# A decoder layer on one core: scores issued earlier, gMLP mixing by pairs of tiles, final roots by groups, and eighteen products that nobody reads

## The chip, the cores and the metric

The kernel runs on one core of one Trainium2 chip. The metric is the device time of one execution in microseconds (us). The kernel before took 1341.56 us, the median of 3 runs (1340.74 to 1343.69). A change of 0.2% of that is 2.7 us.

## The reference, cut to what matters

One decoder layer on a sequence of 1024 tokens with 1024 channels, all in 32-bit floats:

```python
h = rms_norm(x, norm1_g)
q, k, v, z, ga, gg = split(h @ w_in)
a = sliding_window_sink_attention(q, k, v, sinks) @ w_attn_branch     # window 128, 8 heads, 2 kv heads
# gMLP branch: z = gelu(z); u, v = halves of z (512 wide each)
v = layer_norm(v, ln_g, ln_b)                       # over the 512 channels of a position
mixed = einsum("gqp,bcpgd->bcqgd", w_s * causal, v) + b_s    # 8 groups of 64 channels, chunks of 128 positions
g = (u * mixed) @ w_gmlp_branch
x = x + (sigmoid(ga) * a + sigmoid(gg) * g) @ w_out
x = x + hierarchical_moe(rms_norm(x, norm2_g))      # 32 experts, two per token
out = rms_norm(x, final_norm_g)
```

The mixing matrices w_s (128 x 128, one for each of 8 groups) are the same for all eight chunks of 128 positions.

## The kernel before, in words

The 1024 tokens are eight tiles of 128. The five engines run programs written out by hand that meet at semaphores; each engine, and each engine's queue of DMAs, takes its instructions strictly in program order. For products TensorE works in pieces: a weight slab of 128 x 2048 numbers is loaded into `raw` or `arena` by SyncE, split by ScalarE into a rounded part `whi` (L427, `split_hi`) and by VectorE into a remainder `wlo` (L434, `split_lo`), and each product of activations and weights is three matmuls (L446 to L448) with 512 columns. The activations are split in the same way, half a tile at a time (`stage_half`: `sth` at L860, `stl` at L1114). There are 6 slots for split slabs, 3 slots for raw ones up to the experts and 6 from there. A raw slot is loaded again once both parts have been made, and a split slot is written again once TensorE is through with its slab.

The stages come one after the other, each over all eight tiles (`over_tiles`: tiles 0 and 1, a loop over tiles 2 to 5, then tiles 6 and 7; the lists `between` and `before_last` are run after tile 0, after tile 1 and ahead of tile 6):

- Stage A projects q, k and v.
- Stage B (92 to 264 us) does attention, and between its steps the projection to z in eight parts (`z_part(0)` to `z_part(7)`), each six matmuls. For the four pairs of heads j there are: the scores (`scores(j)`, L1561), on VectorE the mask, the maximum and its scaling (`maxima(j)`, L1175, L1178, L1181), on ScalarE the exponentials (L910), on TensorE the transposes (`turn_p(j)`, L1569), on VectorE their copy (`keep_pT(j)`, L1189), and on TensorE the product with v (`values(j)`, L1578). `maxima(j)` writes a buffer shared with pair j - 2 and waits until `turn_p(j - 2)` has read it. Tiles 0, 1 and 6 also split slabs 6, 7 and 8 (`slabs_of_b`), right behind `maxima(1)` on VectorE and behind the first exponentials on ScalarE.
- Stage C runs four times (C0 to C3): a gate projection of 24 matmuls (L446 to L448) in two halves, the transposes of a branch's output between the halves (L1645), and the branch's own projection of 12 matmuls. ScalarE and VectorE split the transposed output (`bth` L954, `btl` L1250), and the second projection waits for both. C0 (264 to 350 us) also does the gMLP: ScalarE takes the GELU of a tile's z (L944), VectorE the layer norm (`ln_stats` L1227 and L1229, `ln_apply` L1234 to L1238, with the root from GpSimd between), TensorE eight products of 64 columns with w_s (L1654), and VectorE adds the bias and multiplies by u (L1263, L1270). VectorE's last step of a tile is the gating (L1276). C0 splits slab 9 in tile 0, slab 10 after tile 0, slab 11 after tile 1, slab 12 ahead of tile 6.
- Stage O is the output projection with the router. Ahead of the experts `keep_busy` issues bf16 products of 512 columns that nobody reads: 10, and then 38.
- The experts (709 to 1300 us): each is one step of 24 matmuls (gate), 24 (up) and the 24 of the expert before it (down), with six slabs of 1 MB to be loaded and split, and rows gathered and scattered by GpSimd. The next expert's rows are transposed at the end of a step (`turn_xs`, L1764), and are split by ScalarE and VectorE before the next step may begin.
- At the end the eight result tiles are read back, squared (ScalarE, L1092), GpSimd makes the root (L693 and L695, `inverse_root`), VectorE scales (L1480), and SyncE stores.

## Time and profile before

| | us |
|---|---|
| median of 3 runs | 1341.56 (1340.74 to 1343.69) |
| the profiled execution's own time | 1343.52 |
| its span | 1341.6 |
| TensorE (PE) busy | 1243.6 (93%) |
| VectorE (DVE) busy | 888.3 (66%) |
| ScalarE (ACT) busy | 707.1 (53%) |
| GpSimd (POOL) busy | 197.0 (15%) |

Busy shares are averages over stages with different limits. A matmul's recorded duration includes the filling of the array and overlaps the next one, so the pace of TensorE is read from one start to the next. An idle time stands in brackets behind a row, with what ended it. The granted clock (PEclk) is 1.00 at 2.4 GHz and 0.50 at 1.2 GHz.

### The profile page before, as it was taken

Reading aid. Unit: us, or ns where it says so; the run is one execution under the profiler, and the core shown is the slowest. Engines: PE = TensorE matmul, PEld = TensorE weight load, DVE = VectorE, ACT = ScalarE, POOL = GpSimd, SP = SyncE. Lnnn points to the kernel's source line nnn. Section 1 sums busy time; section 2 is a strip of 40 time slices with the busy share of each in tenths; the row PEclk is TensorE's granted clock in tenths of the full one; section 3 lists DMA queues with packets and bytes.
Section 4 is the critical chain, followed back from the end, with each engine's and each line's share of the span. In section 5 each row is a group of like instructions: output and inputs, shape, how many; then the busy total and the mean of one; then the engine's idle time right before and its main releaser. Section 6 shows DMA issues by size and latency. Waiting matters only on the chain.

```text
span 1341.6 us, 17927 instructions
## 1 busy us (share of the span) xinstructions
PE 1243.6 (93%) x6063; PEld 1016.9 (76%) x6065; DVE 888.3 (66%) x1018; ACT 707.1 (53%) x818; POOL 197.0 (15%) x242
## 2 busy tenths in 40 slices
PE   6999999999999999999968999999999999999990
PEld 5876787788887878788846888887777877787770
DVE  5446556586434444365545999888888888888863
ACT  4434333443323322242325877777777777777843
POOL 3200000000110001012240121111111111111114
PEclk9999999999999999999978999999999999999995
DMA  9260113265636464636355999999999999999947
GB/s 323 84 208 36 72 45 112 83 237 182 224 100 210 157 220 125 235 134 244 117 220 199 362 362 388 375 362 354 368 372 365 362 356 365 358 363 361 368 135 260
DMA packets 85360, 328.78 MB, mean 245 GB/s; under 512 B 13466, under 2 KB 14650, under 8 KB 60705
## 3 DMA queue, kind: packets, MB, share of 16 engines
q1 hardware_dynamic: 69536, 299.47, 60.3%
q0 software_dynamic: 15456, 28.21, 8.3%
q8 instruction: 46, 0.75, 0.2%
q14 instruction: 34, 0.27, 0.1%
q10 hardware_dynamic: 288, 0.07, 0.0%
HBM read 286.52 MB, written 57.95 MB: 257 GB/s over the span
## 4 chain that ended last, share of the span: by engine, by line
PE 43%; issue 2%; DMA 2%; DVEq 1%; POOL 1%; ACT 1%; DVE 1%; POOLq 0%; SPq 0%; ACTq 0%
PE pA L446 13%; PE pA L448 13%; PE pA L447 13%; PE pX L1764 2%; PE p L1779 1%; DMA acc_d<-xgt 1%; DMA raw<-acc_d 1%; DVEq L1303 0%; POOL hrstd L695 0%; DMA xgt<-h_d,xgt 0%; PE p L1705 0%; DVEq L1314 0%; DMA table_d<-xgt 0%; PE p L1697 0%; DVE xgt L1375 0%
## 5 line engine op out<-in xcount | busy, mean ns | idle before, releaser
L446 PE MATMUL pA<-whi,sth 128*128 128x512 f32 (+1 forms) x1152 | 467.4, 406 | 34.9 <-issue 25.3
L448 PE MATMUL pA<-whi,stl 128*128 128x512 f32 (+1 forms) x1152 | 446.3, 387 | 0.0
L447 PE MATMUL pA<-wlo,sth 128*128 128x512 f32 (+1 forms) x1152 | 444.2, 386 | 0.0
L434 DVE TENSOR_TENSOR wlo<-raw,whi 128x2048 fp32r<-128x2048 f32 x120 | 273.6, 2288 | 41.9 <-ACT whi L427 31.2
L446 PEld LDWEIGHTS pA<-whi,sth 128*128 128x128 f32 x1152 | 218.6, 190 | 89.6 <-issue 47.5
L427 ACT ACTIVATE whi<-raw 128x2048 fp32r<-128x2048 f32 x120 | 229.1, 1916 | 48.9 <-DMA raw<-in_expert_w_down_dram 30.3
L447 PEld LDWEIGHTS pA<-wlo,sth 128*128 128x128 f32 x1152 | 218.7, 190 | 44.4 <-issue 5.7
L448 PEld LDWEIGHTS pA<-whi,stl 128*128 128x128 f32 x1152 | 217.8, 189 | 45.5
L434 DVE TENSOR_TENSOR wlo<-arena,whi 128x2048 fp32r<-128x2048 f32 x95 | 217.0, 2289 | 52.4 <-ACT whi L427 49.4
L427 ACT ACTIVATE whi<-arena 128x2048 fp32r<-128x2048 f32 x95 | 182.4, 1922 | 64.3 <-DMA arena<-in_expert_w_up_dram 47.0
L860 ACT ACTIVATE sth<-xgt 128x512 fp32r<-128x512 f32 (+1 forms) x96 | 60.2, 630 | 175.0 <-PE pA L448 151.9
L1114 DVE TENSOR_TENSOR stl<-xgt,sth 128x512 fp32r<-128x512 f32 x96 | 66.3, 695 | 123.2 <-ACT sth L860 122.4
L446 PE MATMUL pA<-whi,bth 128*128 128x512 f32 x320 | 128.1, 400 | 4.0 <-DVE btl L1423 2.0
L448 PE MATMUL pA<-whi,btl 128*128 128x512 f32 x320 | 124.7, 390 | 0.0
L447 PE MATMUL pA<-wlo,bth 128*128 128x512 f32 x320 | 124.7, 390 | 0.0
L798 POOL DMA_INDIRECT acc_d<-xgt x31 | 63.3, 2041 | 258.0 <-ACT xgt L1041 258.0
L790 POOL DMA_INDIRECT xgt<-h_d,xgt x32 | 37.8, 1182 | 247.2 <-PE pX L1764 223.9
L446 PEld LDWEIGHTS pA<-whi,bth 128*128 128x128 f32 x320 | 60.2, 188 | 15.7 <-issue 2.5
L910 ACT ACTIVATE arena<-arena,nmax 128x256 f32<-128x256 f32 x64 | 32.0, 501 | 72.6 <-DVE nmax L1181 72.6
L448 PEld LDWEIGHTS pA<-whi,btl 128*128 128x128 f32 x320 | 60.1, 188 | 12.7
L447 PEld LDWEIGHTS pA<-wlo,bth 128*128 128x128 f32 x320 | 60.2, 188 | 11.1
L954 ACT CAST bth<-pX 128x512 fp32r<-128x512 f32 x16 | 9.4, 587 | 73.4 <-PE pX L1645 58.9
(199 smaller groups left out, 1213.4 us busy)
## 6 DMA issues: line engine op xcount, KB each, us to landing
arena<-in_expert_w_gate_dram SPq DMA_DIRECT2D x62, 1024.0 KB, 14.1
raw<-in_expert_w_down_dram SPq DMA_DIRECT2D x62, 1024.0 KB, 14.3
raw<-in_expert_w_up_dram SPq DMA_DIRECT2D x33, 1024.0 KB, 13.9
arena<-in_expert_w_up_dram SPq DMA_DIRECT2D x31, 1024.0 KB, 14.3
raw<-in_w_in_dram SPq DMA_DIRECT2D x15, 1024.0 KB, 9.0
arena<-in_x_dram SPq DMA_DIRECT2D x8, 512.0 KB, 4.2
z_d<-arena SPq DMA_DIRECT2D x8, 512.0 KB, 2.7
arena<-z_d SPq DMA_DIRECT2D x8, 512.0 KB, 3.7
```

The source lines that it names most:

```text
L427: nc.scalar.activation(whi[:, base % SPLIT_SLOTS, :], raw_slots[slot], ACT.Copy).then_inc(hi_conv, 1)
L434: nc.vector.tensor_sub(wlo[:, base % SPLIT_SLOTS, :], raw_slots[slot], whi[:, base % SPLIT_SLOTS, :].bitcast(F32)).then_inc(lo_conv, 1)
L446: nc.tensor.matmul(out_ap, hi[:, k, :], wh, start=first, stop=False)
L447: nc.tensor.matmul(out_ap, hi[:, k, :], wl, start=False, stop=False)
L448: return nc.tensor.matmul(out_ap, lo[:, k, :], wh, start=False, stop=last)
L790: pool.indirect_dma_start(out=e_xs[m % 2], out_offset=None, in_=h2_d, in_offset=bass.IndirectOffsetOnAxis(ap=e_row[:, m:m + 1], axis=0), b ...
L798: pool.indirect_dma_start(out=acc_d, out_offset=bass.IndirectOffsetOnAxis(ap=rows_ap, axis=0), in_=e_y, in_offset=None, bounds_check=SEQ - ...
L860: nc.scalar.activation(sth[:, 4 * h:4 * h + 4, :], xgt[:, 4 * h:4 * h + 4, rows(t_next)], ACT.Copy).then_inc(hi_half, 1)
L910: last_ = nc.scalar.activation(b_p[:, j % 2, 256 * m:256 * m + 256], b_p[:, j % 2, 256 * m:256 * m + 256], ACT.Exp, bias=nmax[:, h:h + 1], ...
L1114: V.tensor_sub(stl[:, 4 * h:4 * h + 4, :], xgt[:, 4 * h:4 * h + 4, rows(t_next)], sth[:, 4 * h:4 * h + 4, :].bitcast(F32)).then_inc(lo_hal ...
L1764: last_ = T.transpose(pX[:, k // 4, (k % 4) * P:(k % 4) * P + P], e_xs[m % 2 if item is None else 0][:, k * P:(k + 1) * P], ident)
L1779: last_ = T.transpose(p6[:, k * P:(k + 1) * P], e_hid.rearrange("t (h p k) -> t h k p", h=2, k=2)[:, k // 2, k % 2, :], ident)
```

## The change

It has four parts. (1) In stage B `scores(2)` and `scores(3)` are issued earlier on TensorE, and VectorE does `maxima(2)` ahead of `keep_pT(0)` and `maxima(3)` ahead of `keep_pT(1)`; the split of slab 9 moves from C0's first tile to stage B's last. (2) In C0 the mixing is done once for a pair of tiles: one product takes the 64 columns of both tiles, 128 columns in all, behind the second tile's projection; GELU is done for the v and u halves apart, the z loads are halves too, and SyncE's part of C0 is written out rather than a loop. The bias and the multiplication by u follow for both tiles. (3) The final roots are made for the tile groups (0), (1, 2), (3, 4), (5, 6), (7). (4) Nine unread products follow the first `turn_xs`, and nine more the second.

```diff
+FINAL = ((0, 1), (1, 3), (3, 5), (5, 7), (7, 8))
+        def v_of_pair(g):
+            v = c_z[1][:, GW + g * 64:GW + g * 64 + 64]
+            return bass.AP(v.tensor, v.offset, [v.ap[0], [5120, 2], [1, 64]])
+        mix_of = p67[:, :, :].rearrange("p a (g u d) -> p u (a g) d", u=2, d=64)
...
-            return {(0, 0): [6], (0, 1): [7], (TILES // 2 - 1, 0): [8]}.get((pair, u), []) if type(pair) is int else []
+            return {(0, 0): [6], (0, 1): [7], (TILES // 2 - 1, 0): [8], (TILES // 2 - 1, 1): [9]}.get((pair, u), []) if type(pair) is int else []
...
@@ sync, stage C0 @@
-                    if gmlp:
-                        wait(sp, g_done, t + 1)
-                        sp.dma_start(g_d[rows(t), :], c_g[:, u, :]).then_inc(g_out[u], 16)
-                        if ahead(t):
-                            load_z(t + 2, u, pair + 1)
+                    if gmlp and u == 1:
+                        if not last:
+                            wait(sp, mix_done, pair + 1)
+                            for n in range(2):
+                                load_z(2 * pair + n + 2, n, pair + 1, ("v",))
+                        for n in range(2):
+                            wait(sp, g_done, 2 * pair + n + 1)
+                            sp.dma_start(g_d[rows(2 * pair + n), :], c_g[:, n, :]).then_inc(g_out[n], 16)
+                            if not last:
+                                load_z(2 * pair + n + 2, n, pair + 1, ("u",))
...
@@ gpsimd, the end @@
-            for t in range(TILES):
-                pool.wait_ge(f_sq, t + 1)
-                inverse_root(rstd[:, t:t + 1], f_eps, t + 1, hrstd[:, t:t + 1], f_rstd)
+            for n, (a, b) in enumerate(FINAL):
+                pool.wait_ge(f_sq, b)
+                nc.gpsimd.tensor_tensor(rstd[:, a:b], rstd[:, a:b], epsc[:].broadcast_to([P, b - a]), ALU.add).then_inc(f_eps, 1)
+                pool.wait_ge(f_eps, n + 1)
+                nc.gpsimd.tensor_tensor(hrstd[:, a:b], rstd[:, a:b], mhalf[:].broadcast_to([P, b - a]), ALU.pow).then_inc(f_rstd, 1)
...
@@ scalar, stage C0 @@
-                    if gmlp and not last:
-                        gelu(t + 1, 1 - u, pair + u)
+                    if gmlp:
+                        for n in range(2):
+                            (gelu_u if u else gelu_v)(n, pair)
...
@@ vector, stage B @@
                 for n in slabs_of_b(pair, u):
                     split_lo(dve, n)
+                maxima(2)
                 keep_pT(0)
-                maxima(2)
+                maxima(3)
                 keep_pT(1)
...
-                maxima(3)
...
@@ vector, stage C0: the gating, then @@
+                    if gmlp and u == 0:
+                        ln_stats(t, 0)
+                        dve.drain()
+                        ln_stats(t + 1, 1)
+                        ln_apply(t, 0)
+                    if gmlp and u == 1:
+                        wait(dve, mix_done, pair + 1)
...
+                        for n in range(2):
+                            wait(dve, g_out[n], 16 * pair)
+                            V.tensor_tensor(c_g[:, n, :].rearrange("p (g d) -> p g d", g=GROUPS), mix_of[:, 1 - n, :, :],
+                                            bs[:].unsqueeze(2).broadcast_to([P, GROUPS, GW // GROUPS]), ALU.add)
+                        dve.drain()
+                        for n in range(2):
+                            wait(dve, gelu_u_done, 2 * pair + n + 1)
+                            V.tensor_tensor(c_g[:, n, :], c_g[:, n, :], c_z[n][:, 0:GW], ALU.mult).then_inc(g_done, 1)
...
@@ tensor, stage B @@
                 z_part(2)
+                scores(2)
                 z_part(3)
                 turn_p(0)
-                scores(2)
+                scores(3)
                 z_part(4)
                 turn_p(1)
                 values(0)
-                scores(3)
                 z_part(5)
...
@@ tensor, stage C0, behind the second projection @@
+                    if gmlp and u == 1:
+                        wait(pe, ln_done, t + 1)
+                        wait(pe, g_done, t - 1)
+                        for g in range(GROUPS):
+                            at = g % 4 * 128
+                            last_ = T.matmul((p6, p7)[g // 4][:, at:at + 128], wsT[:, g, :], v_of_pair(g), start=True, stop=True)
+                        last_.then_inc(mix_done, 1)
...
@@ tensor, the experts @@
             turn_xs(0)
+            keep_busy(9)
...
                     turn_xs(e + 1)
+                if e == 0:
+                    for _ in range(9):
+                        T.matmul(p7[:], identb[:], maskb[:, 0:2, :].rearrange("p a n -> p (a n)"), start=True, stop=True)
```

VectorE's instructions in stage B's last tile, from the first `maxima` on, before the change:

```order
L1175 TENSOR_TENSOR arena<-pA1,maskb 128x512
L1178 TENSOR_REDUCE nmax<-arena 128x2
L1181 SCALAR_TENSOR_TENSOR nmax<-nmax,nsinks 128x2
L1189 COPY arena<-p6 128x512
L1175 TENSOR_TENSOR arena<-pA1,maskb 128x512
L1178 TENSOR_REDUCE nmax<-arena 128x2
L1181 SCALAR_TENSOR_TENSOR nmax<-nmax,nsinks 128x2
L1189 COPY arena<-p7 128x512
L1114 TENSOR_TENSOR stl<-xgt,sth 128x512
```

The same engine and place after the change, again from `maxima(1)` on:

```order
L1202 TENSOR_TENSOR arena<-pA1,maskb 128x512
L1205 TENSOR_REDUCE nmax<-arena 128x2
L1208 SCALAR_TENSOR_TENSOR nmax<-nmax,nsinks 128x2
L444 TENSOR_TENSOR wlo<-raw,whi 128x2048
L1202 TENSOR_TENSOR arena<-pA1,maskb 128x512
L1205 TENSOR_REDUCE nmax<-arena 128x2
L1208 SCALAR_TENSOR_TENSOR nmax<-nmax,nsinks 128x2
L1216 COPY arena<-p67 128x512
L1202 TENSOR_TENSOR arena<-pA1,maskb 128x512
L1205 TENSOR_REDUCE nmax<-arena 128x2
L1208 SCALAR_TENSOR_TENSOR nmax<-nmax,nsinks 128x2
L1216 COPY arena<-p67 128x512
```

Both pieces begin with `maxima(1)`. After the change the split of slab 9 (L444) stands behind it, and the three instructions of `maxima(2)` stand ahead of the copy of the first transposed pair instead of behind it.

VectorE's instructions in C0 from tile 0's gating to tile 1's remainder `btl`, before the change, with the layer norm of tile 1 ahead of the gating:

```order
L1227 BN_STATS lnst<-arena 128x6
L1229 BN_AGGR lnmv<-lnst 128x2
L1234 TENSOR_SCALAR arena<-arena,lnmv,lnrs 128x512
L1236 TENSOR_TENSOR arena<-arena,chan 128x512
L1238 TENSOR_TENSOR arena<-arena,chan 128x512
L1276 SCALAR_TENSOR_TENSOR arena<-arena,pA 128x512
L434 TENSOR_TENSOR wlo<-raw,whi 128x2048
L1250 TENSOR_TENSOR btl<-pX,bth 128x512
```

The same engine and place after the change, from the gating on:

```order
L1286 SCALAR_TENSOR_TENSOR arena<-arena,pA 128x512
L1254 BN_STATS lnst<-arena 128x6
L1256 BN_AGGR lnmv<-lnst 128x2
L1254 BN_STATS lnst<-arena 128x6
L1256 BN_AGGR lnmv<-lnst 128x2
L1261 TENSOR_SCALAR arena<-arena,lnmv,lnrs 128x512
L1263 TENSOR_TENSOR arena<-arena,chan 128x512
L1265 TENSOR_TENSOR arena<-arena,chan 128x512
L444 TENSOR_TENSOR wlo<-raw,whi 128x2048
L1275 TENSOR_TENSOR btl<-pX,bth 128x512
```

The layer norm has moved behind the gating, with the statistics of both tiles, so that it now stands between the gating of a pair's first tile and the remainder of the second.

TensorE's instructions around the start of the experts after the change (L1793 are the transposes of an expert's rows; identb marks the unread products):

```order
L1773 MATMUL pA<-maskb,identb 128x512 x38
L1793 MATMUL pX<-con,xgt 128x128 x8
L1773 MATMUL pA<-maskb,identb 128x512 x9
L456 MATMUL pA<-whi,sth 128x512
L457 MATMUL pA<-wlo,sth 128x512
L458 MATMUL pA<-whi,stl 128x512
```

Before the change the first gate product followed the eight transposes directly. Nothing else has moved there.

## Rows read from the trace of the kernel before

**Rows 1.** Timeline, TensorE in stage B: start us, duration us, engine, line

```profile
116.26 0.27 PE L1589 MATMUL pX<-con,arena 128*128 128x128 f32 x1
138.76 0.27 PE L1589 MATMUL pX<-con,arena 128*128 128x128 f32 x1
159.28 0.27 PE L1589 MATMUL pX<-con,arena 128*128 128x128 f32 x1
```

**Rows 2.** Timeline, stage B's tile 0: idle time and its releaser in brackets

```profile
100.18 1.02 PE L1561 MATMUL pA<-arena 128*128 128x512 f32 x2
101.10 2.29 DVE L434 TENSOR_TENSOR wlo<-raw,whi 128x2048 fp32r<-128x2048 f32 x1 [1.45 <-ACT whi L427]
103.31 0.68 DVE L1189 COPY arena<-p 128x512 f32<-128x512 f32 x1
103.91 0.68 DVE L1175 TENSOR_TENSOR arena<-pA,maskb 128x512 f32<-128x512 f32 x1
104.05 1.10 PE L1578 MATMUL pX<-b_v,arena 128*128 128x64 f32 x8 [1.02 <-DVE arena L1189]
105.54 0.69 DVE L1189 COPY arena<-p 128x512 f32<-128x512 f32 x1
```

**Rows 3.** Timeline, TensorE (PE) and its weight loads (PEld), C0 and step 0

```profile
267.06 0.60 PE L1645 MATMUL pX<-con,arena 128*128 128x128 f32 x4
278.40 0.60 PE L1645 MATMUL pX<-con,arena 128*128 128x128 f32 x4
288.85 0.60 PE L1645 MATMUL pX<-con,arena 128*128 128x128 f32 x4
281.37 1.98 PEld L1654 LDWEIGHTS p<-arena,wsT 128*128 128x128 f32 x16
283.27 0.19 PEld L446 LDWEIGHTS pA<-whi,bth 128*128 128x128 f32 x1
721.23 1.02 PEld L1764 LDWEIGHTS pX<-con,xgt 128*128 128x128 f32 x8
```

**Rows 4.** Timeline, ScalarE and VectorE in C0's tiles 0 and 1

```profile
263.50 1.28 ACT L944 ACT_TABLE_LOAD   x1
275.70 0.69 DVE L1227 BATCH_NORM_STATS2 lnst<-arena 128x6 f32<-128x512 f32 x1
279.59 0.68 DVE L1276 SCALAR_TENSOR_TENSOR arena<-arena,pA 128x512 f32<-128x512 f32 x1
280.18 2.29 DVE L434 TENSOR_TENSOR wlo<-raw,whi 128x2048 fp32r<-128x2048 f32 x1
282.39 0.68 DVE L1250 TENSOR_TENSOR btl<-pX,bth 128x512 fp32r<-128x512 f32 x1
```

**Rows 5.** Stretches: busy us by engine, granted clock, DMA share, GB/s

```profile
708.00:713.00 5.00, 4.01 (x11) 3.24 (x12) 3.09 (x2) 0.93 (x1) 0.32 (x1) 0.66 0.40 93
725.00:730.00 5.00, 5.00 (x15) 3.96 (x16) 4.46 (x3) 4.37 (x4) 0.00 (x0) 0.66 0.43 116
924.00:929.00 5.00, 3.46 (x16) 2.57 (x15) 5.00 (x5) 3.80 (x3) 0.00 (x0) 1.00 0.98 379
```

**Rows 6.** Timeline, TensorE at the first two steps of the experts

```profile
708.99 0.77 PE L446 MATMUL pA<-whi,sth 128*128 128x512 f32 x1 [2.47 <-issue]
```

**Rows 7.** Stretches of the experts, columns as in rows 5

```profile
725.50:735.00 9.50, 9.50 (x38) 7.69 (x37) 9.46 (x5) 8.07 (x6) 0.00 (x0) 0.82 0.69 249
735.00:800.00 65.00, 64.75 (x308) 53.81 (x307) 62.01 (x60) 51.80 (x41) 13.39 (x8) 1.00 0.98 363
```

**Rows 8.** Timeline, VectorE behind the second transposes

```profile
725.54 6.70 DVE L434 TENSOR_TENSOR wlo<-raw,whi 128x2048 fp32r<-128x2048 f32 x3 [0.69 <-ACT whi L427]
```

**Rows 9.** Stretch of the end, columns as in rows 5

```profile
1331.00:1339.00 8.00, 0.00 (x0) 0.00 (x0) 4.40 (x4) 1.16 (x3) 4.25 (x5) 0.50 1.03 421
```

**Rows 10.** Page, section 6: issues, KB each, us to landing

```profile
raw<-in_w_in_dram SPq DMA_DIRECT2D x15, 1024.0 KB, 9.0
arena<-z_d SPq DMA_DIRECT2D x8, 512.0 KB, 3.7
```

More of the change, by code:

```diff
@@ L251, in build @@
         pA = [ps("pA0", [P, 2, HALF]), ps("pA1", [P, 2, HALF])]
[L252 to L253 removed]
+        p67 = ps("p67", [P, 2, HALF])
+        p6, p7 = p67[:, 0, :], p67[:, 1, :]
         def area(base, at, *shape):
@@ L1478, in _ @@
             for t in range(TILES):
-                dve.wait_ge(f_rstd, t + 1)
+                dve.wait_ge(f_rstd, 1 + sum(b <= t for a, b in FINAL))
                 V.scalar_tensor_tensor(out=f_x[t], in0=f_x[t], scalar=hrstd[:, t:t + 1], in1=gf,
```

67 lines of the change are left out of this document (28 added, 39 removed).

## The prediction, on record before the changed kernel ran

> **What bounds the kernel now.** I began with the page's busy shares: TensorE works 93% of the span, the next engine 66%, so the first question in each stage is what TensorE waits for. Then I read TensorE's waits stage by stage, then the timeline at the places that the change touches, and last the stretches with the granted clock and the DMA rate. Four things are to be seen.
>
> In stage B a tile without a split takes 20.52 us (138.76 to 159.28) and one with a split 22.50 us (116.26 to 138.76) [rows 1]. The rows of a split tile say why: the split on VectorE runs from 101.10, the copy of the first transposes starts only at 103.31, and `values(0)` idles 1.02 us for it [rows 2]; `turn_p(3)` loses more later in the same tile. So B is TensorE's own work but for 2.0 us in each of the three split tiles.
>
> In C0 TensorE is the bound as well: a tile takes 10.45 us (278.40 to 288.85), tile 0 takes 11.34 (267.06 to 278.40), and the mixing takes 1.90 of that (weight loads from 281.37 to 283.27) [rows 3].
>
> At the experts' start TensorE idles 2.47 us while the new rows are split [rows 6], and again 2.47 us ahead of the second step. After either gap the clock is at half speed for some 3.3 us: 5 us stretches with a mean of 0.66. A shorter gap inside 924 to 929 us (3.46 us busy of 5) left it at 1.00 [rows 5]. From 735 us on the DMA engines are 98% busy at 363 GB/s and VectorE 62.0 of 65 us, beside a TensorE that is never idle [rows 7]: three limits lie within a few per cent of each other.
>
> At the end (1331 to 1339) the DMA engines are full at 421 GB/s [rows 9].
>
> **The change, part by part.** The sum is made against the profiled execution, 1343.52 us; the span and the 1.9 us around it belong to it. It lies 1.96 us above the median of the runs, which I subtract at the end.
>
> *Scores and maxima, tiles without a split.* No instruction is added on TensorE; two score products come earlier. TensorE had no wait there to lose. New is that the copy for `values(0)` stands behind `maxima(2)`, and this cannot start before `turn_p(0)` is done, since it writes the buffer read by it. From there: maxima 1.63 us (103.91 to 105.54) and a copy of 0.69, with 0.2 for the signal 2.5 us [rows 2]. TensorE meanwhile has a score product (about 0.9, from the pair of records of 1.02 us with its fill), a part of z (six matmuls, half of 2.8) and four transposes (0.4), 2.7 us. The cover is 0.1 to 0.2 us; the same holds for `values(1)`. I take a loss of 0.1 us a tile, 0.4 in all; bounds 0 and, where each copy is 0.3 late, 2.4.
>
> *Tiles 0, 1, 6 with a split.* Before, the copy was done at 104.0. Now maxima(2) goes first: 103.31 + 1.63 + 0.69 = 105.6. TensorE reaches `values(0)` 0.9 later than before by the order, so the wait grows from 1.2 to 2.0 us; the later wait of `turn_p(3)` goes, as the last exponentials come earlier. Net 0.1 worse each, 0.3.
>
> *Tile 7* gets slab 9's split and with it the price of a split tile, 2.0 us. Stage B together: 2.7 us slower.
>
> *Mixing.* Per pair, 16 weight loads go and 16 remain, now with 128 columns a product. The 64-column records follow each other at 0.119 us (1.90 over 16), though the transposes, with 128 columns a record, take no longer: 1.02 over 8 is 0.128 [rows 3]. So the weight load sets the pace and the additional columns ride along: 16 x 0.125 = 2.0 us a pair in place of 3.8, a gain of 1.8. Bounds: 1.9 (load alone) and 3.8 (columns alone, no gain).
>
> The Trainium skill (TensorE: Matmul & The Clock Gate, "Step-by-step: what each phase is for") says that a stream of matmuls costs its number of columns, one per cycle. By that rule joining two products saves nothing, and C0's gain of 5.4 below would be zero. The 64-column rows, at nearly the pace of the 128-column ones, speak against it; no product of this form and 128 columns is in the trace.
>
> *First pair of C0.* The mixing saves 1.8. Slab 9 is ready, so tile 0's excess of 0.9 (11.34 less 10.45) goes. But a stall is new. A tile without mixing lasts 10.45 - 1.90 = 8.55 us, and its second projection starts 5.8 us in: a half of the gate products (2.8), then 2.97 from the transposes to what followed (278.40 to 281.37). VectorE after tile 0's end: the table load of 1.28 us, which before ran in an idle ScalarE at 263.50, now stands ahead of the tanh, so the gating starts 1.2 late; gating 0.6 (279.59 to 280.18), layer norm 3.9 (275.70 to 279.59; the second tile's statistics fit into its wait for the root), slab 10's split 2.2 (280.18 to 282.39), `btl` 0.7 [rows 4]. That is 8.6 us against the 5.8 that TensorE has: a stall of 2.8 us. 1.8 + 0.9 - 2.8 = -0.1.
>
> *The other three pairs.* Without a split and the table load the same chain is 0.2 + 0.6 + 3.9 + 0.7 = 5.4 us against 5.8: covered, by 0.4. If that cover is gone, every us is TensorE's. Behind the mixing VectorE has four operations of 0.69, 2.8 us, and then `btl` is due at 5.8; covered, and with slab 11 or 12 in between (2.2) just late: 0.3 for both. 3 x 1.8 - 0.3 = 5.1. C0 together: 5.0 us faster. SyncE now queues the z loads and stores behind `mix_done` and `g_done`; behind it waits the store of the second tile's gate (`am_d`), whose buffer is needed a pair later, so I cost that at nothing.
>
> *Unread products.* Nine of them at full clock take 9 x 0.213 = 1.9 us (512 columns at 2.4 GHz), inside gaps of 2.47, so neither delays TensorE. The gaps left are 0.5 us. If the clock stays up, each saves the window's length times the missing third: 5 x 0.34 = 1.7, the first 1.6 as 0.5 fell into the gap. The first 1.6 moves everything behind it, loads too. The second I take as worth nothing: the three splits behind it keep VectorE busy from 725.54 without a break [rows 8], 9.46 of 9.5 us to 735 [rows 7], the loads wait for the splits, and from 735 the DMA engines are full. Bounds for both together: 0 and 3.3.
>
> *Grouped roots.* They take GpSimd's 1.7 us a tile off the end, leaving VectorE's 1.28 a tile. But the DMA engines are at 421 GB/s until 1339 [rows 9], and the stores wait there. 0; bounds -0.5 (the second tile's store goes 2 us later) and +1.1.
>
> Sum: -2.7 + 5.0 + 1.6 + 0 = 3.9 us faster. 1343.5 - 3.9 = 1339.6; on the median's scale 1341.56 - 3.9 = 1337.7.
>
> **The rivals.**
> - *Both clock repairs count.* For it: TensorE is never idle from 735 to 800, so it may be the true bound there. Against: [rows 7, 8]. Gain 3.9 + 1.7 = 5.6: 1336.0.
> - *The experts do not notice.* For it: DMA engines 98% busy. Against: the loads begin only as the splits allow, and these follow TensorE. Gain 2.3: 1339.3. The Trainium skill (DMA: Bandwidth & Descriptors, "Where 436 GB/s comes from") puts a limit of about 358 GB/s on transfers from HBM; the 363 GB/s here agree, and by that limit the experts' stage ends when its bytes have come.
> - *Columns are paid for*: 128 columns cost twice 64. The 5.4 of three pairs and the 1.8 of the first go: -2.7 (B) - 1.9 (first pair) - 0.3 (edges) + 1.6 = 3.3 us slower: 1344.9. Against it is the pace of the transposes above.
> - *The v halves arrive late* (slower). Place: C0's pairs 1 to 3. Their loads are issued only at `mix_done`, no longer a tile ahead. Price: landing 3.7 us [rows 10] is covered, since ScalarE reads them 6.8 us after `mix_done` (two gate halves and the transposes, then the copies). It decides from 6.8 us on: beside a slab's load they may take its 9.0 [rows 10], 2.2 us late, and as the cover behind is 0.4, three pairs lose up to 2.2 each, 6.6. 3.9 - 6.6 = 2.7 us slower: 1344.3.
>
> **How the numbers follow.** My forecast 0.50 (its own range 1336.4 to 1339.2); both repairs 0.21; the experts do not notice 0.14; columns 0.07; late halves 0.08. What a measurement can tell from no change is 0.2%, 2.7 us, or below 1338.9. Faster: 0.50 x 0.86 + 0.21 + 0.14 x 0.3 = 0.68. Slower (over 1344.2): half of the late halves and most of the columns, 0.09. Same: 0.23. The range leaves out the two slow cases and the far end of the gains: 1334.4 to 1342.2.
>
> **What the changed profile would show.** Right: tile 7 of B at about 22.5 us, the split tiles idle about 2 us at `values(0)`, mixing weight loads of about 2.0 us once a pair, a wait of 2 to 3 us for `btl` in C0's tile 1 and under 0.5 in the other pairs, a clock of 1.00 from 708 on, loads of the experts 1.6 us earlier relative to the first gate, and DMA engines full to the end. Wrong: mixing of 3.8 us a pair; TensorE waiting for `btl` in every pair; the clock falling in spite of the products; an experts' stage whose length is the same, or shorter by over 3 us.

## The result, and the profile after

The changed kernel is slower: 1347.69 us, the median of 10 runs (1344.73 to 1351.64), against 1341.06 (1339.31 to 1343.69, 10 runs) for the kernel before beside it. The ratio is 1.0041 [1.003, 1.0053]. The forecast was 1337.7 with a range up to 1342.2, so both its sign and its range were wrong.

The profiled execution of the changed kernel took 1346.38 us with a span of 1344.6, against 1343.52 and 1341.6 before. The two profiles thus differ by 2.9 us and the medians by 6.6. Part of the loss comes and goes from one execution to the next. This is the account of the profiles by stage, each cell from the start of one named row to the start of another:

| stretch | before | after | predicted |
|---|---|---|---|
| start of the program to the first tile of B | 93.75 | 93.29 (-0.5) | 0 |
| B, first tile to C0's first transposes | 173.31 | 176.76 (+3.5) | +2.7 |
| C0, first transposes to the start of C1 | 82.95 | 85.68 (+2.7) | -5.0 |
| C1 to the experts' first transposes | 355.45 | 355.64 (+0.2) | 0 |
| experts, first to last transposes | 571.61 | 568.91 (-2.7) | -1.6 |
| from there to the end | 64.53 | 64.32 (-0.2) | 0 |

C0 alone missed by 7.7 us. First the page of the changed kernel: section 1 (busy us, share of the span, instructions), and from section 5 the products of C0 to C3 with the branch's output (busy us and mean ns of one, then the idle time ahead of them and what ended most of it).

```profile
PE 1244.3 (93%) x6016; PEld 1014.7 (75%) x6019; DVE 884.3 (66%) x1018; ACT 709.0 (53%) x826; POOL 203.7 (15%) x236
L456 PE MATMUL pA<-whi,bth 128*128 128x512 f32 x320 | 129.1, 403 | 10.7 <-DVE btl L1275 8.6
```

The busy time of TensorE is almost what it was (1243.6), although 32 of the 64 mixing products are gone: the waits and the clock decide. The second row names the new wait, 8.6 us for `btl`: 2.71 and 4.55 in C0, and 1.35 in C2, where the kernel before has 1.32 as well.

**Stage B.** The timeline of the changed kernel, TensorE, tiles 0 and 1: the last transposes of q and k of a tile (they answer [rows 1]), and the first `values(0)` of tiles 0 and 1 [rows 2].

```profile
115.72 0.27 PE L1618 MATMUL pX<-con,arena 128*128 128x128 f32 x1
105.20 1.10 PE L1607 MATMUL pX<-b_v,arena 128*128 128x64 f32 x8 [1.79 <-DVE arena L1216]
127.65 1.75 PE L1607 MATMUL pX<-b_v,arena 128*128 128x64 f32 x8 [1.81 <-DVE arena L1216]
```

Both split tiles wait 1.8 us for the copy, as forecast (2.0). But the same eight products took 1.10 us behind the first wait and 1.75 behind the second. The stretches around the two waits (busy us of PE, PEld, DVE, ACT and POOL, granted clock, DMA share, GB/s) show why:

```profile
103.00:108.00 5.00, 3.21 (x22) 2.67 (x21) 4.67 (x10) 2.71 (x9) 0.00 (x0) 1.00 0.00 0
126.00:131.00 5.00, 3.35 (x12) 2.98 (x13) 4.23 (x9) 2.75 (x10) 0.00 (x0) 0.69 0.01 2
```

Behind equal waits the clock stayed at 1.00 once and fell once: tile 0 lasted 22.43 us and tile 1 24.08 (from 115.72 to 139.80). Five traces, this one and four of the experiments, have this order of B. In them the clock fell in ten of the fifteen split tiles, always behind a wait of 1.76 to 1.81 us, and each fall made the tile some 1.6 us longer.

**C0.** The timeline of the changed kernel, TensorE: transposes of the branch's output (L1674), mixing (L1703) and the two large waits. They answer [rows 3].

```profile
270.05 0.60 PE L1674 MATMUL pX<-con,arena 128*128 128x128 f32 x4
278.70 0.60 PE L1674 MATMUL pX<-con,arena 128*128 128x128 f32 x4
284.77 0.61 PE L456 MATMUL pA<-whi,bth 128*128 128x512 f32 x1 [2.71 <-DVE btl L1275]
293.70 0.60 PE L1674 MATMUL pX<-con,arena 128*128 128x128 f32 x4
308.29 1.95 PE L1703 MATMUL p<-arena,wsT 128*128 128x128 f32 x16
327.39 1.95 PE L1703 MATMUL p<-arena,wsT 128*128 128x128 f32 x16
348.52 0.77 PE L456 MATMUL pA<-whi,bth 128*128 128x512 f32 x1 [4.55 <-DVE btl L1275]
```

The middle pairs do what was forecast: 16 mixing records in 1.95 us with 128 columns each, and 19.10 us a pair (308.29 to 327.39) against 20.9 before. Tile 1 lasts 15.00 us (278.70 to 293.70), and tile 7 has a wait of 4.55 us that the forecast did not have. The stretches around the waits, columns as above:

```profile
280.00:285.00 5.00, 2.29 (x11) 1.61 (x10) 4.84 (x6) 3.37 (x6) 1.38 (x2) 0.99 0.93 289
285.00:290.00 5.00, 5.00 (x20) 4.07 (x20) 3.30 (x6) 1.13 (x1) 0.00 (x0) 0.67 0.18 67
345.00:350.00 5.00, 1.48 (x4) 1.22 (x5) 2.16 (x4) 2.93 (x6) 0.00 (x0) 0.64 0.57 217
```

The clock is low behind each of these waits too. What tile 7 waits for is seen one step back. The timeline of the changed kernel, SyncE's issues (SPq) and ScalarE's row in tiles 6 and 7:

```profile
333.97 1.21 SPq L474 DMA_DIRECT2D raw<-in_w_in_dram  x2
336.04 1.04 SPq L592 DMA_DIRECT2D srch_d<-bth  x1
337.13 0.75 SPq L594 DMA_DIRECT2D srcl_d<-btl  x1
347.07 0.59 ACT L982 CAST bth<-pX 128x512 fp32r<-128x512 f32 x1 [9.49 <-DMA srcl_d<-btl]
```

ScalarE may write `bth` again only when the stores of tile 6's `bth` and `btl` have landed (`srcT_out`). These stores are issued behind two loads of 1 MB, slabs 13 and 14, and the second lands 9.9 us after its issue (337.13 to 347.07). In the kernel before the loads stood ahead of the stores as well, and ScalarE waited there too. These are its rows, with `btl` and TensorE's second projection of tile 7:

```profile
332.04 1.03 SPq L464 DMA_DIRECT2D raw<-in_w_in_dram  x2
333.66 0.66 SPq L579 DMA_DIRECT2D srch_d<-bth  x1
334.37 0.67 SPq L581 DMA_DIRECT2D srcl_d<-btl  x1
343.44 0.59 ACT L954 CAST bth<-pX 128x512 fp32r<-128x512 f32 x1 [7.20 <-DMA srcl_d<-btl]
344.06 0.69 DVE L1250 TENSOR_TENSOR btl<-pX,bth 128x512 fp32r<-128x512 f32 x1 [2.30 <-ACT bth L954]
346.53 0.47 PE L446 MATMUL pA<-whi,bth 128*128 128x512 f32 x1
```

There `btl` was done at 344.75, 1.8 us before TensorE needed it, because the mixing of 1.9 us stood between the transposes and the second projection. Counted from the start of tile 6's transposes (330.68 before, 331.92 now), two things have moved. First, TensorE is at tile 7's second projection 3.8 us sooner: tile 6 is 1.8 us shorter (8.70 us where it was 10.46), and the mixing no longer stands ahead of the projection in tile 7 either. Second, `btl` is ready 2.4 us later. Of these, 1.5 us come from the issue of the last store, 5.2 us behind the transposes instead of 3.7: SyncE first issues two v halves, two stores of g and two u halves (329.36 to 332.91), waiting for `g_done` between them. The other 0.9 us are a longer landing, 9.9 us where it was 9.0. Together that is 6.2 us against a cover of 1.8, which leaves 4.4 of the 4.55.

**The experts' start.** Stretches of the changed kernel that answer [rows 5], columns as above:

```profile
711.00:716.00 5.00, 4.11 (x22) 2.66 (x23) 2.42 (x2) 2.36 (x3) 1.03 (x1) 1.00 0.54 181
726.00:731.00 5.00, 4.42 (x24) 2.92 (x24) 2.91 (x3) 4.01 (x4) 0.99 (x1) 1.00 0.73 248
```

The clock is 1.00 behind both transposes. The first two steps take 14.54 and 15.02 us where they took 16.00 and 16.66.

**The end.** The changed kernel's stretch that answers [rows 9], and VectorE's first and last scalings:

```profile
1334.00:1342.00 8.00, 0.00 (x0) 0.00 (x0) 4.68 (x4) 1.15 (x2) 3.40 (x4) 0.50 1.03 420
1325.54 1.28 DVE L1509 SCALAR_TENSOR_TENSOR raw<-raw,hrstd,xgt 128x1024 f32<-128x1024 f32 x1 [19.57 <-POOL hrstd L872]
1337.06 2.48 DVE L1509 SCALAR_TENSOR_TENSOR arena<-arena,hrstd,xgt 128x1024 f32<-128x1024 f32 x2
```

The last two scalings need one root between them, but the DMA engines carry 420 GB/s to the end as before (421).

### The profile page after: what moved, and what is told of

Its sections match the earlier page's. It is cut to its first block and busy times, and to the rows that moved or that the text cites. A ratio compares the mean times of both kernels' runs of the same rounds, so it can differ in the third digit from the quotient of the medians.

```text
span 1344.6 us, 17795 instructions
## 1 busy us (share of the span) xinstructions
PE 1244.3 (93%) x6016; PEld 1014.7 (75%) x6019; DVE 884.3 (66%) x1018; ACT 709.0 (53%) x826; POOL 203.7 (15%) x236
## 5 line engine op out<-in xcount | busy, mean ns | idle before, releaser
L444 DVE TENSOR_TENSOR wlo<-raw,whi 128x2048 fp32r<-128x2048 f32 x120 | 273.1, 2287 | 39.6 <-ACT whi L437 32.9
L444 DVE TENSOR_TENSOR wlo<-arena,whi 128x2048 fp32r<-128x2048 f32 x95 | 216.8, 2288 | 53.8 <-ACT whi L437 50.2
L823 POOL DMA_INDIRECT acc_d<-xgt x31 | 67.3, 2172 | 241.5 <-ACT xgt L1068 241.5
L815 POOL DMA_INDIRECT xgt<-h_d,xgt x32 | 42.3, 1323 | 252.1 <-PE pX L1793 185.0
L1286 DVE SCALAR_TENSOR_TENSOR arena<-arena,pA 128x512 f32<-128x512 f32 x32 | 22.0, 688 | 48.2 <-PE pA L1694 27.4
```

The source lines that it names most:

```text
L444: nc.vector.tensor_sub(wlo[:, base % SPLIT_SLOTS, :], raw_slots[slot], whi[:, base % SPLIT_SLOTS, :].bitcast(F32)).then_inc(lo_conv, 1)
L815: pool.indirect_dma_start(out=e_xs[m % 2], out_offset=None, in_=h2_d, in_offset=bass.IndirectOffsetOnAxis(ap=e_row[:, m:m + 1], axis=0), b ...
L823: pool.indirect_dma_start(out=acc_d, out_offset=bass.IndirectOffsetOnAxis(ap=rows_ap, axis=0), in_=e_y, in_offset=None, bounds_check=SEQ - ...
L1286: gated = V.scalar_tensor_tensor(out=c_out[:, u, :], in0=c_out[:, u, :], scalar=1.0, in1=pA[u][:, 1, :], op0=ALU.add, op1=ALU.mult)
```

## The experiments

My theory after the result had three parts: the wait of tile 7 comes from the place of two loads in SyncE's order; every long wait costs the clock too; and the order of B wins nothing. The rivals: that the mixing itself is dearer, that the products nobody reads disturb the loads, and that the new order of B gives back in C0 what it costs. Every ratio is to the kernel before on the same chip. Its median there was 1341.66 us beside four of the runs (loads behind the stores, B as before, both nines alone, roots alone), 1342.79 beside four (order of B alone, TensorE's half of it, slab 10 ahead of C0, all together) and 1341.80 beside the other four. Each kernel was profiled once.

**The loads behind the stores.** The changed kernel, with slabs 13 and 14 loaded behind tile 6's stores:

```diff
-                        if t == TILES - 2:
-                            load_slabs(n0, n0 + 1)
                         stage_c(t // 2, t % 2, t == 0, t == TILES - 1)
...
                         sp.dma_start(srcl_d[rows(t), :], ...).then_inc(srcT_out, 16)
+                        if gmlp and type(t) is int and t == TILES - 2:
+                            load_slabs(SLAB_C1 + 3, SLAB_C1 + 4)
```

> The changed kernel with one edit: SyncE issues the 1 MB loads of slabs 13 and 14 behind tile 6's two stores of the transposed source (srch, srcl) in C0, not ahead of them. Theory (the stores queue behind the loads, ScalarE's copy bth of tile 7 waits for them, TensorE idles 4.55 us in tile 7 and its clock then falls): the stores land 3 to 5 us after issue, tile 7's projection waits under 0.5 us, the clock stays at 1.00 from 345 to 355 us, C0 is about 6 us shorter than in the changed kernel; against the kernel before about the same to 1 us slower. Rival (the z halves and g stores of the pair are what the queue is full with, or VectorE is late): tile 7 still waits over 3 us and the time is that of the changed kernel, 0.4% above before.

Measured: 1343.32 us (12 runs), 1.0014 [1.0004, 1.0024]. Its timeline, SyncE and ScalarE in tiles 6 and 7, TensorE's second projection of tile 7, and a stretch:

```profile
337.45 0.71 SPq L594 DMA_DIRECT2D srcl_d<-btl  x1
338.25 1.50 SPq L474 DMA_DIRECT2D raw<-in_w_in_dram  x2
343.65 0.59 ACT L982 CAST bth<-pX 128x512 fp32r<-128x512 f32 x1 [3.68 <-PE pX L1674]
346.75 0.47 PE L456 MATMUL pA<-whi,bth 128*128 128x512 f32 x1 [0.37 <-issue]
345.00:350.00 5.00, 4.39 (x19) 2.97 (x18) 3.90 (x8) 2.25 (x4) 0.59 (x1) 1.00 1.01 342
```

ScalarE now waits for the transposes alone, the wait of 4.55 is 0.37, and the clock is 1.00 where it was 0.64. From C0's first transposes to the experts' the kernel takes 434.24 us against 441.32, 7.1 us less. Issued at 337.45, the store lands 5.9 us later instead of 9.9. In tile 7 alone, from its transposes to the start of C1, the kernel takes 8.78 us against 15.11: 6.3 us less, 4.2 of them the wait and 2.1 the clock. The cause of the missed wait is shown. The medians differ by 4.4 only, and in the profiles other parts moved against it: in this profile tiles 0, 1 and 6 of B all lasted 24.07 to 24.09 us (in the changed kernel's own profile one of them), and the experts took 570.27.

**B as before.** The changed kernel with the old order of scores, maxima and copies in B on both engines, and slab 9 split in C0's tile 0 again:

```diff
                 z_part(2)
-                scores(2)
                 z_part(3)
                 turn_p(0)
-                scores(3)
+                scores(2)
                 z_part(4)
                 turn_p(1)
                 values(0)
+                scores(3)
...
+                    if gmlp and first:
+                        split_hi(act, 9)
```

> The changed kernel with stage B as before: scores, maxima and copies in the old order, and slab 9 split in C0's tile 0 again. Theory (B's part is a pure loss of 3.4 us: tile 7's split 1.6, tile 1's longer wait with the clock fall behind it 1.6, the rest 0.2): C0 starts at 264.3 us of the span in place of 267.2; slab 9's split in C0's tile 0 may cost up to 1 us there, so 2 to 3 us faster than the changed kernel, 0.2% above before. Rival (the order of the scores pays and the split alone costs): B lasts as long as in the kernel before only by accident, and C0's start moves by 1.6 or less.

Measured: 1343.89 us, 1.0012 [0.9999, 1.0025]. B's split tiles are 22.51, 22.49 and 22.50 us, none with a fall. Tile 0 of C0 lasts 11.13 us and tile 1 12.39. TensorE's wait in tile 1, and the stretch behind it:

```profile
282.22 0.47 PE L456 MATMUL pA<-whi,bth 128*128 128x512 f32 x1 [1.67 <-DVE btl L1277]
285.00:290.00 5.00, 5.00 (x34) 4.42 (x33) 3.83 (x7) 0.00 (x0) 0.00 (x0) 1.00 0.30 106
```

With slab 9 in tile 0 the wait of tile 1 is 1.67 and the clock stays; C0's tiles 0 and 1 take 23.5 us together against 23.65 in the changed kernel. So what tile 0 gains when slab 9 goes (8.65 us instead of 11.13), tile 1 loses again by its longer wait and the clock behind it (15.00 instead of 12.39), and B's tile 7 pays 1.6 on top. By the medians, B's order and the split's place together are worth 3.8 us of the 6.6. Tile 7 of C0 still has its wait, 4.20 us here, as this kernel issues the loads ahead of the stores.

**The order of B alone.** The changed kernel, with only the split of slab 9 back in C0 (the last two lines of the diff above and their like on VectorE):

> The changed kernel with slab 9 split in C0's tile 0 again, the new order of scores and maxima kept. Theory (the copy for values(0) stands behind a maximum, and the longer wait of 1.8 us in the split tiles can let the clock fall, by chance of its phase): tile 7 of B at 20.6 us, tiles 0, 1 and 6 each at 22.4 us or, where the clock falls, 24.1; tiles 2 to 5 at 20.6 against 20.5. Rival (only tile 7's split matters): tiles 0, 1 and 6 at 22.5 in every run. Tile 7 of C0 waits over 3 us as in the changed kernel.

Measured: 1347.81 us (10 runs), 1.0044 [1.003, 1.0059]: as slow as the changed kernel. Tiles 0 and 1 of B lasted 24.05 and 24.04 us, tile 6 22.47, behind the same wait:

```profile
127.69 1.40 PE L1611 MATMUL pX<-b_v,arena 128*128 128x64 f32 x8 [1.79 <-DVE arena L1218]
```

Against the run above only B's order differs, and the ratios are 1.0044 and 1.0012 with intervals that do not overlap. So of B's two changes it is the order that costs, through a wait behind which the clock falls in some tiles and not in others. The same is seen in tile 0 of C0, which took 12.73 us here and 11.13 above. Both kernels wait 2.19 us there; stretches of this one and then of the one above:

```profile
275.00:280.00 5.00, 5.00 (x17) 3.94 (x16) 1.47 (x3) 2.42 (x3) 0.00 (x0) 0.66 0.26 98
```

```profile
273.00:278.00 5.00, 5.00 (x26) 4.14 (x25) 2.99 (x7) 2.16 (x3) 1.32 (x4) 1.00 0.37 107
```

A fall here and none there, for 1.6 us. That fall has no cause in the edit. In the profiles this kernel saves 1.5 us in tile 7 of B, but its tiles 0 and 1 of C0 take 25.06 us where the changed kernel takes 23.65, and it has one more fall in B. Its wait in tile 7 of C0 is 5.07.

**TensorE's half of that order.** The kernel before, with `scores(2)` and `scores(3)` issued earlier on TensorE and VectorE's order left:

```diff
                 z_part(2)
+                scores(2)
                 z_part(3)
                 turn_p(0)
-                scores(2)
+                scores(3)
                 z_part(4)
                 turn_p(1)
                 values(0)
-                scores(3)
```

> The kernel before with TensorE's new order of the scores alone; VectorE keeps its old order (copies ahead of the maxima). Theory (VectorE's order is what lengthens the wait, TensorE's order alone is harmless): the split tiles take 22.5 us or less, with 0.9 us less of a wait ahead of values(0), no clock fall, tiles 2 to 5 stay at 20.5; time as before within 0.1%. Rival (issuing the scores early is itself the harm): split tiles over 22.5 us, wait for values(0) of 1.8 us.

Measured: 1343.12 us, 1.0003 [0.9992, 1.0015]. Its tile 0 of B:

```profile
101.94 1.10 PE L1578 MATMUL pX<-b_v,arena 128*128 128x64 f32 x8 [0.16 <-DVE arena L1189]
108.67 0.66 PE L1569 MATMUL p<-con,arena 128*128 128x128 f32 x4 [1.05 <-ACT arena L910]
```

The wait at `values(0)` is down from 1.02 [rows 2] to 0.16, one of 1.05 at a `turn_p` takes its place, and a split tile is 22.52 us as before. Tiles without a split became 20.74 to 20.90, 0.2 to 0.4 longer, which neither theory had expected. The work of the vector engines sets a split tile; TensorE's order only chooses where the wait stands.

**The products nobody reads, alone.** The kernel before with both nines:

```diff
             turn_xs(0)
+            keep_busy(9)
...
                     turn_xs(e + 1)
+                if e == 0:
+                    for _ in range(9):
+                        T.matmul(p7[:], identb[:], maskb[:, 0:2, :]..., start=True, stop=True)
```

> The kernel before with the eighteen unread products alone. Theory of the trace of the changed kernel (both clock falls go, and both count): the clock stays 1.00 from 708 to 735 us of the span, the start of the third expert step comes 3.1 us earlier, and the total is 2.7 to 3.3 us faster than before (0.2%). My prediction's step (only the first counts, the loads and splits bound the rest): 1.6 us. Rival (the experts' stage ends when its bytes have come): 0 us.

Measured: 1339.69 us, 0.999 [0.998, 1.0]. The first two steps take 14.50 and 15.02 us, 3.1 less than before, and of these 1.3 us (by the ratio) to 2.0 (by the medians) are left at the end. Where the rest goes one profile can't say. In this one, an execution faster than the median (1337.29 us), nothing is given back: from the first transposes to the last it takes 567.93 us against 571.61, 3.7 less. In the seven other profiles that have both nines, all of kernels with the paired mixing, the steps from the third on take 539.4 to 542.2 us, and in the four that have none 537.7 to 539.8.

**The first nine alone** (the first line of that diff):

> The kernel before with the first nine unread products alone (behind the first transposes of an expert's rows). Both my prediction's step and the theory that both count expect the clock at 1.00 from 708 to 724 us, the second transposes 14.5 us behind the first in place of 16.0, and the clock still falling at 726. In the total: 1.5 us by the prediction's step; by the theory that both count in full also 1.5; by the rival that the bytes bound the stage 0.

Measured: 1338.56 us, 0.9979 [0.9968, 0.999]. Steps of 14.50 and 16.65 us. Its stretch behind the second transposes has the fall that was left in:

```profile
720.00:725.00 5.00, 3.94 (x11) 3.20 (x12) 4.32 (x3) 5.00 (x3) 0.35 (x1) 0.68 0.50 170
```

**The second nine alone** (the rest of that diff):

> The kernel before with the second nine unread products alone. The first interval between transposes stays at 16.0 us, the second falls from 16.65 to 15.0. In the total: 0 us by my prediction's step (VectorE's splits and the loads bound what follows), 1.6 us by the theory that both count, and then the steps that follow keep their 17.73 us and the lead stays to the end.

Measured: 1340.72 us, 0.9984 [0.9973, 0.9996]. Steps of 17.35 and 15.03 us, where I had looked for a first step of 16.0. The first spell of low clock was longer:

```profile
705.00:710.00 5.00, 4.50 (x11) 3.56 (x12) 2.60 (x2) 0.45 (x1) 0.00 (x0) 0.50 0.44 122
710.00:715.00 5.00, 5.00 (x20) 4.05 (x19) 0.00 (x0) 0.93 (x2) 0.00 (x0) 0.85 0.35 146
```

Two kernels without any of these products show the same pair of steps (17.36 and 15.03 with TensorE's order alone, 16.83 and 15.04 with the late splits below), so it isn't the second nine that lengthen the first step. In both the second wait is as long as ever and has no product in it, and the clock stays up behind it. This is TensorE's order alone:

```profile
723.29 0.47 PE L446 MATMUL pA<-whi,sth 128*128 128x512 f32 x1 [2.47 <-issue]
723.00:728.00 5.00, 4.71 (x21) 3.91 (x22) 4.32 (x3) 5.00 (x4) 0.00 (x0) 1.00 0.45 126
```

The two first steps together are 32.66 us in the kernel before, and 32.38, 32.39 and 31.87 in these three: alone, the second nine gain 0.3 at most over it. Behind the first nine they gain 1.6 (29.52 against 31.15). By their intervals both nines are worth 0 to 2.7 us, the first alone 1.3 to 4.3 and the second alone 0.5 to 3.6. That the two add up isn't seen.

**The roots alone.** The kernel before with `FINAL` and its three lines:

> The kernel before with the grouped roots alone. Theory (the DMA engines are full from 1331 to 1339 us, the stores end when the bytes are through): within 0.7 us of before, and VectorE's last scaling ends about 1 us earlier relative to the first read-back. Rival (GpSimd's 1.7 us a tile set the end): 1 to 1.5 us faster. Other rival (the second tile's store 2 us later leaves the queues idle): 0.5 to 1 us slower.

Measured: 1340.88 us, 1.0 [0.9986, 1.0013]. From the first read-back's issue to the span's end it is 23.9 us (1314.21 to 1338.1), against 24.4 before (1317.16 to 1341.6) and 24.5 in the changed kernel. The roots are worth nothing that can be measured.

**Slab 10 and the table ahead of C0.** The kernel of the first experiment, with slab 10 split and the GELU's table loaded before tile 0 of C0, rather than the table within tile 0 and the split after it:

```diff
+                if gmlp:
+                    split_hi(act, 10)
+                    nc.scalar.activation(scrap_a[:], epsc[:], ACT.Gelu_apprx_tanh)
...
+                if gmlp:
+                    split_lo(dve, 10)
```

> The changed kernel with the stores first (as in the run with that edit alone) and slab 10 split ahead of C0's tile 0, where ScalarE and VectorE idle 4 us, with the GELU table loaded there by a one-column activation nobody reads. Theory (table load and split stand between the gating and btl of tile 1): TensorE's wait in C0's tile 1 goes from 2.7 to under 0.3 us, with it the clock fall of 1.6, tile 1 to tile 2 takes 10.5 us in place of 14.8; 4.3 us faster than with the stores first alone, so 0.15% under the kernel before. Rival (VectorE's layer norm alone is too long for the pair): a wait of over 1 us remains.

Measured: 1336.26 us (7 runs), 0.9961 [0.9943, 0.9978]. Two rows of its timeline, the transposes of tiles 1 and 2:

```profile
278.79 0.60 PE L1679 MATMUL pX<-con,arena 128*128 128x128 f32 x4
289.33 0.60 PE L1679 MATMUL pX<-con,arena 128*128 128x128 f32 x4
```

Tile 1 takes 10.54 us in place of 15.00 (14.81 in the first experiment): the wait for `btl` and the clock behind it are both gone, 4.3 us. From one pair's first transposes to the next pair's it is now 19.15 to 19.19 us, and the kernel is faster than before although its B still lost 1.6 us twice. By the ratios the step from the first experiment is 7 us. Tile 1 explains 4.3 of it, and 1.6 in the profiles is one fall less in B; the run doesn't part slab 10's place from the table's.

**Products nobody reads in C0's wait.** The kernel of the first experiment again, and in place of removing the wait ten of the bf16 products stand in it:

```diff
                     slab_ready(pe, slab0 + 2)
+                    if gmlp and type(t) is int and t == 1:
+                        for _ in range(10):
+                            T.matmul(p7[:], identb[:], maskb[:, 0:2, :]..., start=True, stop=True)
```

> The changed kernel with the stores first, and ten unread products of 512 columns in C0's tile 1, ahead of the second projection, where TensorE waits 2.7 us for btl. Theory (the clock falls because of the wait, and that costs 1.6 us on top of it): the clock stays at 1.00 from 280 to 295 us, the next transposes follow tile 1's after 13.2 us in place of 14.8. Rival (the clock has another reason there, such as the 128-column products): it falls all the same, 14.8 us.

Measured: 1342.28 us (10 runs), 1.0002 [0.999, 1.0013]. TensorE's rows and the stretch behind the wait:

```profile
282.40 2.11 PE L1681 MATMUL p<-maskb,identb 128*128 128x512 bf16 x9
285.05 0.47 PE L456 MATMUL pA<-whi,bth 128*128 128x512 f32 x1 [0.54 <-DVE btl L1275]
285.00:290.00 5.00, 4.95 (x30) 4.42 (x31) 3.75 (x7) 1.42 (x1) 0.00 (x0) 1.00 0.24 91
```

Tile 1 takes 13.44 us against 14.81: the wait of 2.7 stays and the clock's share, 1.4, goes. This takes wait and clock apart: of the 4.3 us above, 1.4 were the clock's. The products of 128 columns are still there, so they are not what lowers it. The median, though, moved by no more than its scatter.

**The splits late in B.** The kernel before, with the splits of slabs 7 and 8 late in their tile, on VectorE behind the last copy in place of behind `maxima(1)`, on ScalarE behind its copy of z's v half in place of behind the first exponentials:

```diff
                 exps(0)
                 for n in slabs_of_b(pair, u):
-                    split_hi(act, n)
+                    if n not in {8, 7}:
+                        split_hi(act, n)
...
                 nc.scalar.activation(b_z[:, 1, :], pA[0][:, 0, :], ACT.Copy, scale=scale).then_inc(zv_read, 1)
+                for n in slabs_of_b(pair, u):
+                    if n in {8, 7}:
+                        split_hi(act, n)
...
                 keep_pT(3)
+                for n in slabs_of_b(pair, u):
+                    if n in {8, 7}:
+                        split_lo(dve, n)
```

> The kernel before with one edit: slabs 7 and 8 are split late in tiles 1 and 6 of B (VectorE behind the last copy, ScalarE behind the evacuation of zv). Theory (a split costs 2 us only since it stands ahead of the copy and the exponentials that TensorE waits for): tiles 1 and 6 take 20.5 us in place of 22.5, tile 0 stays at 22.5, 4 us faster in all (0.3%). Rival (what is won ahead of the experts is lost again there): the same tiles, but under 2 us in the total.

Measured: 1336.64 us (6 runs), 0.9957 [0.9941, 0.9973]. Tiles 1 and 6 take 20.46 and 20.47 us in place of 22.50, as long as a tile without a split. That is 4.1 us; the medians differ by 5.2, with an interval of 3.6 to 7.9. The price of 2.0 us that the forecast took as that of a split tile was the price of the split's place.

**All that won, together.** Paired mixing, products nobody reads and roots of the change; the stores first; slab 10 and the table early; the order of B as before; the splits of 7, 8 and 9 late in tiles 1, 6 and 7 of B:

> The attempt at a better kernel: paired mixing, stores first, slab 10 and the GELU table ahead of C0, the old order of scores and maxima, all eighteen unread products, grouped roots; and in stage B the splits of slabs 7, 8 and 9 stand late in their tiles (behind the last copy on VectorE, behind the evacuation of zv on ScalarE), where VectorE idles 2.5 us. Theory: tile 0 of B 22.5 us, tiles 1, 6 and 7 at 20.5 to 21.1, C0 at 9.6 us a tile on average, experts 3.1 us less at their start: 10 to 12 us faster than before, 1330 (0.992). Rival (what TensorE gains ahead of the experts is given back to the loads): under 5 us.

Measured: 1331.74 us (1328.59 to 1334.54, 6 runs), 0.9912 [0.9893, 0.993]: 11 us below the kernel before. Two of the waits left, in tile 0 of B and in tile 0 of C1:

```profile
102.42 1.10 PE L1620 MATMUL pX<-b_v,arena 128*128 128x64 f32 x8 [1.03 <-DVE arena L1223]
343.20 0.47 PE L1702 MATMUL pA<-whi,bth 128*128 128x512 f32 x1 [1.02 <-DMA bth<-srch_d]
```

In C0 TensorE waits 1.09 us at the start (0.99 before) and nowhere over 0.4 us after that. C2 has a wait of 1.80 us for `btl` (1.32 before), with a clock of 0.66 behind it. B's tile 0 takes 22.50 us (slab 6, whose split is still early), tiles 1 to 6 take 20.43 to 20.58, and tile 7 with the late slab 9 lasts 21.12 to C0's start (20.96 before, without a split). C0's pairs are 19.1 to 19.2. From the first tile of B to the experts' first transposes it takes 603.84 us against 611.71, 7.9 less, and the first two steps of the experts save 3.1. The profiled execution was the slowest of its six (1334.54) and gave those 3.1 back in the later steps (571.72 us for the experts against 571.61), so it lies 9.0 below the profile of before, and the medians 11.

## Why the prediction was wrong, by its own steps

- **B's tiles without a split: right.** 20.59 to 20.61 us, 0.1 longer each, as the sum had it.
- **The split tiles 0, 1, 6: the wait right, its price wrong.** The wait at `values(0)` is 1.8 us (forecast 2.0) and without a fall of the clock the tile is 22.43 to 22.48 (forecast 22.6). But the longer wait lets the clock fall in some tiles, each 1.6 us: in one of three in the changed kernel's profile and in two or three of three in the four others with this order. The step failed where it netted the longer wait against the later one that goes, and did not ask what the clock does behind one longer wait. [Rows 5, 6] already showed a wait of 2.47 us with a clock of 0.66 behind it.
- **Tile 7 of B: right in size** (22.57 us to C0's start, where it was 20.96: 1.6 for 2.0, with a wait of 1.34 at `values(0)` and no fall). That the split could stand where it costs nothing is the finding of the late splits.
- **Mixing: right.** 1.95 us for the 16 records of a pair (forecast 2.0) and 19.10 us a pair (forecast 19.1). The rival that columns are paid for falls. The Trainium skill (TensorE: Matmul & The Clock Gate, "Step-by-step: what each phase is for") has throughput as one column a cycle; for this form the trace does not agree: twice the columns took 1.95 us where 64 took 1.90 [rows 3].
- **C0's first pair: the wait right, its consequence missed.** 2.71 us for `btl` (forecast 2.8), and then a clock of 0.67, 1.4 us by the run with products in the wait (1.75 by the tile's length: 15.00 less 10.54 and 2.71). The forecast reckoned only the wait and wrote -0.1 us for the pair, which lost 1.9 (23.65 against 21.79): 1.8 of the 7.7 that C0 missed.
- **C0's last pair: the step that failed most.** "I cost that at nothing" was said of SyncE's new order, with one thing named behind it, the gate's store. What stood behind it as well were the stores of `bth` and `btl`, with two 1 MB loads between, and the next tile's `bth` waits for them. And nothing was reckoned for TensorE needing `bth` sooner, though the forecast itself had the shorter tile and the mixing behind the second projection. The cost was a wait of 4.55 us, and by the run with the stores first another 2.1 of clock behind it. The last pair gained 1.65 us in the sum (1.8 less half of the 0.3 for slabs 11 and 12) and lost 4.5: 6.1 of the 7.7. I had looked at the u and v halves. They land in time, ScalarE's GELUs wait for no load, so the rival of the late v halves falls too; its mechanism (SyncE's new order and a transfer beside a slab's load) was near, its place wrong. The Trainium skill (DMA: Bandwidth & Descriptors, "Queues, rings and completion order") says that each DMA engine takes a queue's descriptors in ring order; the traces agree: a store of 256 KB took 9.9 us behind two loads of 1 MB, and 5.9 with the loads issued after it.
- **Products nobody reads: the total near, the attribution open.** The clock stays at 1.00 as forecast, and 1.3 to 2.0 us are left at the end for the 1.6 of the sum. "The second is worth nothing" is neither shown nor refuted. Behind the first nine the second take 1.6 us off the second step in the same way, but without any product the clock sometimes stays up there by itself, and how much of the lead lasts differs from profile to profile. From 746 us on the loads run at 365 GB/s before and 366 after. The interval of the run with both nines, [0.998, 1.0], is 0 to 2.7 us: it leaves out the 3.3 of "both count" and can't part the forecast's 1.6 from the 0 of "the experts do not notice".
- **Roots: right,** 0 by their own run, for the reason given: 420 GB/s to the end.

The waits came out nearly all as described; what failed was the cost of SyncE's queue, put at nothing, and that waits were priced at their length alone. The profile-to-profile error is C0's 7.7 us less 1.1 for the experts and about 0.3 in smaller terms: 6.9, from -3.9 to +3.0 in the span. On the medians another 3.8 us come on top: before's profile was 2.5 us above the median beside it, and after's, with only one fall of the clock in B, 1.3 below its own. Of the changed kernel's ten executions the four quickest had a mean granted clock of 0.976 to 0.978 and the six others 0.974 to 0.975. That fits more falls in those, but nothing places them.

One thing stays open: what decides whether the clock falls behind a wait of some 1.8 to 2.5 us. The same instructions with the same wait show both outcomes, and no run controlled it.

## What to carry to other kernels

When a change rewrites one engine's DMA order, follow each buffer that a later step writes again to the store that frees it, and look at what is queued between: a small store behind a large load inherits the load's landing time. Check also whether the change brings forward the moment at which that buffer is needed. Price a wait of TensorE of some 2 us with the clock that may go behind it (1.4 to 2.1 us here), not with its length alone. Where such a wait can't be avoided, products nobody reads kept the clock up in every trace here that has them in it. Before reordering the waiting engine, ask whether the work it waits for can stand at the tile's end: moving two splits took 2 us off each of their tiles, and 5 off the median, without touching the order that the change had rewritten.

## What the runs showed of the hardware that was not expected

- Behind a wait of 1.8 us in B the clock fell in some tiles and not in others (24.04 to 24.09 against 22.43 to 22.48 us a tile, with the same instructions). So it did behind a wait of 2.19 us in C0 (12.73 against 11.13), and even one of 2.47 us ahead of the second expert step left the clock at 1.00 in two kernels without the unread products. Behind the 2.7 us of C0's tile 1 and the 4.2 to 5.1 us of its tile 7 it was low each time in the four kernels that have them unfilled (0.52 to 0.70 over the 5 us behind). In B and C0 it never fell behind a wait of 1.0 to 1.67 us.
- The two low spells at the experts' start came in two patterns, 16.0 and 16.66 us or 17.36 and 15.03, which of the two is not set by the change: the same code shows both.
- A 32-bit product of 128 columns costs no more than one of 64: 0.122 and 0.119 us a record in C0.
